# Eight modulation tiles moved from two attentions to behind two expert stages

## The edit

Tiles 12 to 15 move from the first attention to behind the first expert stage, and tiles 24 to 27 from the second attention to behind the second. SyncE loads them before it waits for the gather. ScalarE copies them out before it weights the gathered rows. Eight tiles are left in each of the first two attentions, spread at every fourth step of the first and every second of the second, and in the first the column products stand ahead of two waits of the values. The sine for the last block's position angles and the squares for the norms now stand inside the expert function.

```diff
+        TAIL_MODS = [(12, 16), (24, 28), (36, 36)]
...
-        mod_tiles(4, 16)
+        mod_tiles(4, 12)
...
         moe_tiles(0, 96)
+        mod_tiles(*TAIL_MODS[0])
...
-        mod_tiles(16, 28)
+        mod_tiles(16, 24)
...
         moe_tiles(1, 96)
+        mod_tiles(*TAIL_MODS[1])
...
-            return (KT if n < 16 else QT)[:, at:at + 512]
+            return (QT if 16 <= n < 24 or n >= 28 else KT)[:, at:at + 512]
...
-        MOD_IN = [{2 + 2 * i: 4 + i for i in range(12)}, {2 + i: 16 + i for i in range(12)}, {1 + i: 28 + i for i in range(8)}]
+        MOD_IN = [{2 + 4 * i: 4 + i for i in range(8)}, {1 + 2 * i: 16 + i for i in range(8)}, {1 + i: 28 + i for i in range(8)}]
...
                 if mo.m < 2:
 
+                    for _ in range(*TAIL_MODS[mo.m]):
+                        static_tile(n)
+                        n += 1
                     for c in range(mo.C):
                         sp.wait_ge(sem(mo.s(f"rb{c}")), mo.n(f"rb{c}", 32))
...
+            def mods(lo, hi):
+
+                for n in range(lo, hi):
+                    mod_tile(n)
+                    if n > lo:
+                        mod_cols(n - 1)
+                mod_cols(hi - 1)
...
-                def values(q):
+                def values(q, mod):
                     u = units[2 * q]
+                    if q:
+                        pe.wait_ge(sem("o_out"), 2 * q)
+                    if mod is not None:
+                        mod_cols(mod)
                     pe.wait_ge(sem("pt_dve"), 2 * q + 2)
                     pe.wait_ge(sem("pt_act"), 2 * q + 2)
-                    if q:
-                        pe.wait_ge(sem("o_out"), 2 * q)
...
-                    if a - 1 in MOD_IN[0]:
-                        mod_cols(MOD_IN[0][a - 1])
                     if a >= 3 and a % 2:
-                        values((a - 3) // 2)
+                        values((a - 3) // 2, MOD_IN[0].get(a - 1))
...
             experts(moes[0])
+            mods(*TAIL_MODS[0])
...
             experts(moes[1])
+            mods(*TAIL_MODS[1])
...
+                raws(lo + 2)
+                if mo.m == 1:
+                    act.wait_ge(sem("ang"), 1)
+                    act.activation(rope2[:, :, :, :], ang[:, :, :, :], ACT.Sin).then_inc(sem("rope2"), 1)
+                raws(hi)
                 for c in range(mo.C):
                     act.wait_ge(sem(mo.s(f"rb{c}")), mo.n(f"rb{c}", 32))
                     act.activation(fetched(c, 0), fetched(c, 0), ACT.Copy, scale=wt[:, c, 0:1]).then_inc(sem(mo.s("weighted")), 1)
+                if mo.m < 2:
+                    squares((4, 2)[mo.m], XU[mo.m], WK[:, 0:1024])
...
-            mod_out((0, 16, 48), (1, 0, 16))
+            mod_out((0, 16, 48))
...
             experts(moes[0])
+            mod_out((1, 0, 16), done=TAIL_MODS[0][1])
             chunk_rstd(4)
...
-            mod_out((1, 16, 48), (2, 0, 16))
+            mod_out((1, 16, 48))
...
+            mod_out((2, 0, 16), done=TAIL_MODS[1][1])
             chunk_rstd(2)
```

More of the change, by code:

```diff
@@ L522, in mod_bank @@
             return 3 if n in (0, 2) else 7
-        MODN = [1, 2, 3]
+        MODN = [1, 3, 5]
         PD0 = [0, 20, 44]
@@ L1538, in experts, with raws @@
                     act.nop()
+                lo, hi = TAIL_MODS[mo.m]
+                taken = lo
+                def raws(n):
+                    nonlocal taken
+                    while taken < min(n, hi):
+                        mod_raw(taken)
+                        taken += 1
+                raws(lo + 2)
[3 more added lines that the diff above has]
+                raws(hi)
                 for c in range(mo.C):
@@ L1556, in _ @@
             experts(moes[0])
-            squares(4, XU[0], WK[:, 0:1024])
             norm(1)
@@ L1569, in _ @@
             experts(moes[1])
-            act.wait_ge(sem("ang"), 1)
-            act.activation(rope2[:, :, :, :], ang[:, :, :, :], ACT.Sin).then_inc(sem("rope2"), 1)
-            squares(2, XU[1], WK[:, 0:1024])
             norm(2)
@@ L1658, in columns, with mod_out @@
                 mod_out((0, 0, 16))
-            def mod_out(*parts):
+            def mod_out(*parts, done=None):
                 last = parts[-1]
-                dve.wait_ge(sem("mod_done"), 12 * last[0] + last[2] // 4)
+                dve.wait_ge(sem("mod_done"), done or 12 * last[0] + last[2] // 4)
                 for m, lo, hi in parts:
```

## The program it belongs to

```python
mod = silu(c) @ w_mod + b_mod           # 1024 -> 6 * 1024
h = rms_norm(x, g) * (1 + scale) + shift
x = x + gate * (attention(h) @ w_out)
h = rms_norm(x, g2) * (1 + scale2) + shift2
x = x + gate2 * experts(h)              # 32 experts, the best two for each token
```

## Where the time went without the edit

| quantity | value |
|---|---|
| median of 3 runs | 2227.05 us (2226.55 to 2231.69) |
| the profiled execution | 2227.65 us, span 2225.9 us |
| TensorE busy | 1911.0 us, 86% |
| VectorE busy | 718.5 us, 32% |
| ScalarE busy | 389.8 us, 18% |
| a slice inside an expert stage that waits for transfers | 427 GB/s |
| ScalarE copies out of PSUM, 128x512, mean | 639 ns |
| chain of waits | PE 56%, DMA 27%, DVE 11%, ACT 3% |

### One profiled run, no edit

One profiled execution on the slowest core, in us unless ns is written; L12 is line 12 of the kernel. 1 busy time (PEld: TensorE's weight loads), 2 busy tenths in 40 slices (PEclk: granted clock), 3 DMA queues, 4 the chain that ended last, 5 costly groups with the idle time before them and its releaser, 6 DMA issues.

```text
span 2225.9 us, 30307 instructions
## 1 busy us (share of the span) xinstructions
PE 1911.0 (86%) x11975; PEld 1134.9 (51%) x11975; DVE 718.5 (32%) x1814; ACT 389.8 (18%) x865; POOL 20.5 (1%) x39
## 2 busy tenths in 40 slices
PE   6978887999999995799967998888884976899995
PEld 3434444666666653344534655444552754466652
DVE  2766546211111112760655111101113375422111
ACT  2125521000000001211421000000002122111111
POOL 0000000000000001000000000000000000000000
PEclk9989997999999998899988999999997998899997
DMA  9526604799999996812835999999995445479993
GB/s 295 213 76 221 196 0 152 302 429 426 426 427 427 427 426 257 302 61 72 323 151 191 395 428 425 428 428 426 428 426 211 156 143 235 162 297 423 423 423 139
DMA packets 134559, 656.32 MB, mean 295 GB/s; under 512 B 17624, under 2 KB 23231, under 8 KB 88926
## 3 DMA queue, kind: packets, MB, share of 16 engines
q1 hardware_dynamic: 114848, 621.42, 69.4%
q10 hardware_dynamic: 17342, 25.65, 3.3%
q0 software_dynamic: 2304, 8.39, 1.1%
HBM read 629.22 MB, written 26.21 MB: 294 GB/s over the span
## 4 chain that ended last, share of the span: by engine, by line
PE 56%; DMA 27%; DVE 11%; ACT 3%; issue 2%; SPq 0%; ACTq 0%; POOL 0%; DVEq 0%; POOLq 0%
DMA ring<-in_w_dram 22%; PE PS L1053 10%; PE PS L819 8%; PE PS L1094 6%; PE PS L1029 6%; PE PS L997 5%; PE PS L1061 4%; DMA ring<-in_w_up_e_dram 3%; PE PS L738 2%; PE PS L1100 2%; PE PS L1192 1%; PE PS L948 1%; PE PS L925 1%; PE PS L753 1%; PE PS L878 1%
## 5 line engine op out<-in xcount | busy, mean ns | idle before, releaser
L1053 PE MATMUL PS<-ring,WK 128*64 128x256 f32 x3968 | 448.6, 381 | 37.8 <-DMA ring<-in_w_dram 35.0
L1053 PEld LDWEIGHTS PS<-ring,WK 128*64 128x64 f32 x3968 | 276.7, 137 | 192.8 <-DMA ring<-in_w_dram 52.6
L2101 DVE TENSOR_TENSOR WK<-PS,WK 128x256 f32<-128x256 f32 x80 | 34.0, 425 | 804.6 <-PE PS L1053 657.9
L1029 PE MATMUL PS<-WK,QT 128*128 128x128 f32 x2048 | 248.1, 282 | 8.3 <-DVE WK L2064 8.3
L1029 PEld LDWEIGHTS PS<-WK,QT 128*128 128x128 f32 x2048 | 238.9, 196 | 26.1 <-issue 17.3
L1094 PE MATMUL PS<-ring,WK 128*64 128x512 f32 x1008 | 229.2, 596 | 25.5 <-DMA ring<-in_w_dram 23.6
L1294 ACT ACTIVATE V<-PS 128x512 f32<-128x512 f32 (+3 forms) x120 | 76.7, 639 | 847.9 <-PE PS L1094 640.9
L819 PE MATMUL PS<-ring,HT 128*128 128x512 f32 x512 | 223.7, 592 | 0.0
L819 PEld LDWEIGHTS PS<-ring,HT 128*128 128x128 f32 x512 | 95.4, 190 | 111.0 <-issue 111.0
L1094 PEld LDWEIGHTS PS<-ring,WK 128*64 128x64 f32 x1008 | 70.9, 137 | 143.3 <-issue 134.6
L2090 DVE COPY WK<-PS 128x1024 f32<-128x1024 f32 x48 | 58.8, 1225 | 197.5 <-PE PS L1029 197.5
(11 more groups left out here) (304 smaller groups left out, 1737.7 us busy)
## 6 DMA issues: line engine op xcount, KB each, us to landing
ring<-in_w_dram SPq DMA_DIRECT2D x187, 2048.0 KB, 24.0
ring<-in_w_mod_dram SPq DMA_DIRECT2D x24, 2048.0 KB, 8.2
ring<-in_w_gate_e_dram SPq DMA_DIRECT2D x30, 1024.0 KB, 14.3
ring<-in_w_up_e_dram SPq DMA_DIRECT2D x30, 1024.0 KB, 16.9
ring<-in_w_down_e_dram SPq DMA_DIRECT2D x15, 2048.0 KB, 19.4
ring<-in_w_ada_dram SPq DMA_DIRECT2D x12, 2048.0 KB, 9.4
ybuf<-V ACTq DMA_DIRECT2D x128, 128.0 KB, 7.6
ring<-in_w_in_c_dram SPq DMA_DIRECT2D x6, 2048.0 KB, 19.2
```

What stands on the lines that cost most here:

```text
L1029: ins = pe.matmul(PS[:, B_T + k // 4, (k % 4) * P:(k % 4) * P + P], lhsT=Q4[:, t, k * P:(k + 1) * P], rhs=PICK[:, t, :], start=(t == 0), s ...
L1053: ins = pe.matmul(PS[64 * h:64 * h + 64, B_H1 + g, 0:256], lhsT=XT[:, k, 64 * par:64 * par + 64], rhs=wv[:, k, 256 * h:256 * h + 256], sta ...
```

## Measured

The kernel needs nearly the same time, 0.26% less.

The changed kernel takes 2224.68 us (median of 10 runs, 2222.93 to 2230.47) where the kernel before takes 2231.24 us beside it (median of 10, 2226.55 to 2233.45). The ratio is 0.9974, 95% interval 0.9964 to 0.9984: about 0.26% or 5.8 us faster (0.0026 x 2231), with 3.6 to 8.0 us by the interval. The forecast was 2218 us, 9 us faster than the 2227.05 us (median of three runs) that it started from. The profiled spans are 2222.5 us after and 2225.9 before.

A forecast was written before the change was run, and what follows sets the result against it. Weight transfers through six ring slots bound the expert stages, leaving attentions and tails to price. Terms -7 -6 +3 +1 sum to -9 us: 2218 us predicted, range 2208 to 2229.

The forecast's parts named there:

- The first attention, -7 us: First attention, TensorE the pace: a removed tile returns about 1.6 us, 2 us allowed in wide pairs; 7 us saved.
- The second attention, -6 us: Second attention: four tiles less are 11.5 us of TensorE; half counted for its existing gaps, 6 us saved.
- What an attention gains moves the expert stage rigidly: First two expert stages end on weight transfers through six ring slots, so an attention ending sooner moves the following stage rigidly.
- The first tail, +3 us: Behind expert stage one: ten loads land no sooner than 876.4; stores and gather share the transfers, 3 us lost to collision.
- ScalarE's copies ahead of the weighting: First tail: four copies before weighting the first gathered chunk, done at 879 against a weighting that began at 880.72.
- The second tail, +1 us: Behind expert stage two: one expert load fewer follows; 1 us charged for extra ScalarE and VectorE work.
- TensorE's clock: Lower clock only in the slower case: attentions return 3 us, tails held 8 and 3 us, 2235 us; slower chance 0.13.

The follow-up runs named there:

- all five profiles with the new schedule: Changed kernel, its repeat, thin loads (256 KB for 2 MB), copies between weightings, and both edits; against the kernel before: 0.9974, 0.9984, 0.9960, 0.9976, 0.9951.
- the second profile: The changed kernel run again with no edit, against the kernel before: ratio 0.9984 (0.9973 to 0.9995), 3.6 us faster.
- thin-load run: Changed kernel with each of the eight tiles behind the expert stages loading 256 KB in place of 2 MB; ratio 0.9960 (0.9947 to 0.9973).

## Looking back

### Why the prediction was right in its attentions' sum and wrong in its tails

The main cause of the outcome: the attentions gained what was forecast, about 13 us, and the tails behind the expert stages gave 9.2 of it back where 4 had been forecast. The larger part of the 9.2, 5.7 us (3.1 and 2.6), is that the four modulation tiles loaded ahead of the gather are still on their way when the last expert's result is stored, and the gather has to wait for that store. Adding only those transfers to the kernel before, with no work for any engine, made it 0.36% slower (0.24 to 0.49%), 8 us, and lengthened the two tails by 4.2 and 2.7 us. The other 3.4 us are products of the last experts at half clock.

**The first attention, -7 us: right as a sum, not in its price for a tile.** It was priced at 1.6 to 2 us for each of four removed tiles, less than their 2.87 us of TensorE, as part turns into waiting for the softmax. The stretch fell from 245.36 to 238.42 us, 6.9 us, both at a mean granted clock of 0.94. But two pairs of narrow units, which had two tiles in 13.87 us, took 13.22 with one, and the next four steps went from 16.16 to 15.53: a removed tile returned 0.65 and 0.63 us there, not 1.6. TensorE isn't the pace any more when every second pair has no tile; it waits up to 2.1 us for ScalarE, 3.55 us over the two pairs where it had been 1.60. What made up for it: 1.6 us came from value products that had run at half clock (3.54 us against 1.95), about 2 and 1.4 us from tiles among wider pairs, and the last stretch, from 246.25 us before and 240.94 after, was 1.1 us shorter although one more tile is started in it, at a granted clock of 0.96 against 0.92. The first of these stretches lost 0.4 us. That the sum is so close is in part luck. With the lower clocks of other profiles the stretch took 242.0 us in two with the new schedule and 250.9 in the second with the old one.

**The second attention, -6 us: right.** Half of the tiles' 11.5 us was counted, and 252.61 fell to 246.29, 6.3 us. Two units with one tile take 9.18 us where two with a tile each took 10.58: 1.40 of 2.87 us comes back, and 1.16 us is a wait for VectorE that had not been there. The two profiles compared have the same mean granted clock here, 0.96.

**What an attention gains moves the expert stage rigidly: nearly right.** The second stage kept its length (526.89 and 526.57 us, with output projection and routing). The first was 1.1 to 1.8 us longer in all five profiles with the new schedule (575.2 to 575.9 against 574.14), and 0.46 longer in the kernel before with loads added. Of the changed kernel's 1.42 us, 1.1 come before the last wait for an expert load; why wasn't found.

**The first tail, +3 us: the right cause, too small.** The forecast counted ten loads after the last one that TensorE waits for and had the fourth new tile in place at 876.4 us, so that ScalarE's four copies would be done at 879, before the weighting at 880.72. For the stores and the gather, which share the transfers, it added 3 us that it worked out from no row. The fourth tile was waited for until 876.09, so that count was good, though the lead should have brought it 5 us sooner: ten loads took 54.1 us and not 49, as the transfers moved 425 GB/s up to 850 us, 392 from there to 873 and 162 after it, where 427 had been taken for all. ScalarE was ready at 878.67 and waited 2.04 us for the rows (0.69 in the second profile). The wait that grew is the last store's: it takes 5.50 us to land in place of 2.37, since the DMA engines move 395 GB/s in the stretch ahead of it where they had 45. The gather behind it grew little (its first rows took 5.17 us against 5.03). Another 1.70 us went to the last expert's products at half clock, in one of the two profiles of the changed kernel. The tail grew by 5.05 and 3.77 us in those.

The Trainium skill, page "DMA: Bandwidth & Descriptors", section "Queues, rings and completion order", says that each DMA engine takes turns between the queues that have work for it, a packet at a time. The store is on ScalarE's queue and the loads on SyncE's, and by that rule a store shares each engine with the loads and isn't behind all of them. The traces agree: the store lands 2.6 to 3.9 us late, and in the first tail the one issued by 867.43 us had landed at 872.93, ahead of the load that was issued at 854.8 and landed 21.1 us later.

**ScalarE's copies ahead of the weighting: the mechanism exists, hidden behind the store.** With the eight loads cut to an eighth the gather started in the old time, but the first tail stayed at 46.69 us, as the weighting now waited for the fourth copy at 880.55. Most of that lateness, 3.3 us, was the clock again: the modulation products ahead of the copy ran at a granted clock of 0.50 and took 2.97 and 3.32 us in place of 1.92, and one group of column products 1.87 in place of 1.05. About 0.9 us is left for the copies themselves (an estimate, the tail's 4.1 us less these 3.3). With two copies moved behind the first weightings as well the tail was 42.69 (42.58 before the change). Moving the copies with the loads in full left it at 46.57. So in these profiles removing either wait alone gained nothing in that tail; that the second was as long as the first came from the clock.

**The second tail, +1 us: the step that failed most.** One expert load fewer follows there; the forecast charged this tail 1 us for added ScalarE and VectorE work and nothing for a store that waits on transfers. Its store takes 5.00 us against 2.39. Without half-clock products the tail is 36.1 to 36.5 us with the loads and 33.4 to 33.8 with thin ones, 33.65 before: 2.5 us are the transfers, and added ScalarE and VectorE work costs nothing that shows. The other 1.7 us are the clock.

**TensorE's clock: left out of the sum of the tails.** The last expert's products of stage two ran at a granted clock of 0.53, the 1.2 GHz level for most of it, at first and took 5.37 us in place of 3.68, behind 1.93 us without work, a gap that the kernel before has as well. That came in all five profiles with the new schedule, with full and with thin loads, and in neither of the two with the old one, loads or not. So it goes with the schedule and not with the transfers. What in it moves the fall of the clock there was not tried. In the first tail all five have such a stretch too; in one profile it lies on the last expert's products (1.70 us on the chain) and in four on the modulation products behind them. In the second block, whose code is unchanged, the profiles with the new schedule are 1.1 to 2.8 us longer, and one half-clock group is to be seen there as well: eight products at 1790 us took 4.44 us, 2.75 before. The 2.26 us that the changed kernel regains at its end is mostly the same thing the other way round: the last products took 3.68 us and 5.38 before.

Put together for the profiled pair: -13.3 for the attentions, +9.2 for the tails, +1.4 for the first expert stage, +0.5 at the start, +1.3 and -2.3 and -0.3 for the rest, -3.4 in all. The timed difference is larger, 5.8 us, as single profiles of one kernel lie some microseconds apart, mostly in the first layer, with the clock granted there; in a second comparison it was 3.6 us. The forecast's error is its term for the tails, +4 where the pair shows +9.2: the late store was charged in the first tail only, where the two tails show 5.7 us of it, and the half clock, 3.4 us, was taken as nothing there.

### What to carry to other kernels

A transfer moved into "idle" time has to be set against every small transfer that the critical chain still makes there. Here a store of 256 KB, 2.4 us alone, took 5.0 to 6.3 us beside prefetches. Count where the last prefetch lands, and look at each wait of the chain in that stretch, not only at the engine that gets new work. When a tail doesn't shrink after one cause is removed, look for a second wait close behind it before giving the first one up, and compare the granted clock in both traces before a longer wait is put down to more work.

### What the runs showed of the hardware that was not expected

- The store of the last expert's rows (two transfers of 128 KB) landed in 2.37 to 2.39 us with no loads around it and in 5.00 to 6.30 us beside 2 MB loads. The gather's first rows took 5.02 to 5.64 us either way.
- A half-clock group can be tied to the schedule: the same 16 matmuls took 5.37 to 5.38 us in five profiles with the new one and 3.68 in two with the old, while the same products one stage earlier were slow in one profile of seven.
- In the thin-load run, products of a modulation tile took 2.97 and 3.32 us in the first tail and 1.92 otherwise, at a granted clock of 0.50. Each such tile holds up the copy behind it: the copies followed each other by 3.7 and 5.1 us there, and by 2.8 us at full clock.
- The first layer's projections and attention took 238.1 to 238.4 us at a mean granted clock of 0.94 and 242.0 at 0.92 to 0.93, in kernels with the same schedule there.
